# Gathering the rows of the last eight expert slots in three rounds: u, first half of v, second half of v

**Profile.** One profiled execution on the slowest core, in us unless ns is written; L12 is line 12 of the kernel. 1 busy time (PEld: TensorE's weight loads), 2 busy tenths in 40 slices (PEclk: granted clock), 3 DMA queues, 4 the chain that ended last, 5 costly groups with the idle time before them and its releaser, 6 DMA issues. The chain is left out here.

```text
span 949.6 us, 10175 instructions; the slowest of 8 cores (938.5 to 949.6 us)
## 1 busy us (share of the span) xinstructions
PE 793.4 (84%) x3092; PEld 519.4 (55%) x3092; DVE 569.4 (60%) x1011; ACT 303.4 (32%) x507; POOL 172.4 (18%) x169
## 2 busy tenths in 40 slices
PE   8998999999999989889975469677777777687687
PEld 6677788888888746556864224243342424232235
DVE  5476676675766636658856645455656556565454
ACT  7244431312313135688621202121121212132323
POOL 0305000000000000000003133243433333333230
PEclk9989999999999999999988678898888989778699
DMA  7703201101100579955998899999999999999991
GB/s 218 200 15 91 87 23 45 45 23 45 29 17 1 164 225 300 323 213 210 319 335 278 318 319 332 333 334 334 327 326 325 340 333 340 336 322 316 340 340 58
DMA packets 30806, 210.81 MB, mean 222 GB/s; under 512 B 4416, under 2 KB 6032, under 8 KB 10912
## 3 DMA queue, kind: packets, MB, share of 16 engines
q0 software_dynamic: 19200, 135.93, 43.1%
q1 hardware_dynamic: 11408, 74.23, 23.8%
q10 hardware_dynamic: 144, 0.00, 0.0%
HBM read 209.59 MB, written 0.55 MB: 221 GB/s over the span
## 5 line engine op out<-in xcount | busy, mean ns | idle before, releaser
L1690 PE MATMUL peer_expert_acc<-peer_rows,peer_diagonal 128*128 128x512 f32 x508 | 274.8, 702 | 120.0 <-ACT peer_diagonal L1764 120.0
L1622 POOL DMA_INDIRECT peer_rows<-in_peer_uv,peer_expert x128 | 146.2, 1142 | 674.4 <-DVE peer_expert L1835 409.3
L1690 PEld LDWEIGHTS peer_expert_acc<-peer_rows,peer_diagonal 128*128 128x128 f32 x508 | 111.9, 227 | 275.6 <-issue 275.6
L1887 DVE SCALAR_TENSOR_TENSOR peer_rows<-peer_rows,peer_h 128x1024 f32<-128x1024 f32 x128 | 154.8, 1226 | 122.1 <-DMA peer_rows<-in_peer_uv,peer_expert 119.6
L349 PE MATMUL banks<-split_input,prefix_w_hi 128*128 128x512 f32 x320 | 90.5, 403 | 3.5 <-DVE split_input L688 1.4
L349 PE MATMUL prefix_odd_banks<-split_input,prefix_w_hi 128*128 128x512 f32 x320 | 91.6, 408 | 0.0
L1759 ACT ACTIVATE peer_hidden<-peer_hidden 128x4 f32<-128x4 f32 (+1 forms) x38 | 7.8, 207 | 235.3 <-DVE peer_rows L1887 235.2
L735 DVE SCALAR_TENSOR_TENSOR prefix_conv<-prefix_padded,prefix_taps,prefix_conv 128x1024 f32<-128x1024 f32 x60 | 77.1, 1285 | 6.4 <-DVE prefix_padded_c L715 0.4
L349 PEld LDWEIGHTS banks<-split_input,prefix_w_hi 128*128 128x128 f32 x320 | 59.5, 188 | 20.5 <-issue 7.1
L349 PEld LDWEIGHTS prefix_odd_banks<-split_input,prefix_w_hi 128*128 128x128 f32 x320 | 60.5, 190 | 17.7 <-issue 3.9
L349 PE MATMUL banks<-split_input,prefix_w_lo 128*128 128x512 f32 x160 | 50.8, 398 | 0.0
(11 more groups left out here) (341 smaller groups left out, 1057.9 us busy)
## 6 DMA issues: line engine op xcount, KB each, us to landing
stream<-in_w_stream SPq DMA_DIRECT2D x25, 2048.0 KB, 12.6
prefix_w_raw<-in_w_xbc SPq DMA_DIRECT2D x24, 512.0 KB, 3.7
prefix_staging<-in_x_t SPq DMA_DIRECT2D x8, 512.0 KB, 6.5
peer_rows<-in_peer_uv,peer_expert POOLq DMA_INDIRECT x128, 10.7
halo_h<-in_x_t SPq DMA_DIRECT2D x1, 1024.0 KB, 11.6
bias<-scratch_rel_row POOLq DMA_DIRECT2D x1, 1024.0 KB, 9.2
experts_keys<-in_peer_keys SPq DMA_DIRECT2D x1, 1024.0 KB, 13.3
halo_h<-in_w_ple SPq DMA_DIRECT2D x1, 1024.0 KB, 11.6
```

Of the source, the lines that this page charges most:

```text
L1622: pool.indirect_dma_start(rows[:, r, :], None, a["peer_uv"], bass.IndirectOffsetOnAxis(ap=expert[:, slot:slot + 1], axis=0)).then_inc(gath ...
L1690: mm = pe.matmul(expert_acc[:, half, :], diagonal[:, slot % DIAGONALS, :], rows[:, slot % RING, D + half * HALF:D + (half + 1) * HALF], st ...
L1887: dve.scalar_tensor_tensor(out=u, in0=u, scalar=1.0, in1=h[:], op0=ALU.mult, op1=ALU.mult, accum_out=hidden[:, slot:slot + 1]).then_inc(do ...
```

**Timings so far.**

| | before |
|---|---|
| median of 3 runs | 958.79 us (954.05 to 965.14) |
| profiled execution, its own time | 951.17 us |
| its span, slowest core (core 7) | 949.6 us |
| spans of the 8 cores | 938.5 to 949.6 us |
| busy in the span: PE, DVE, ACT, POOL | 84%, 60%, 32%, 18% |
| DMA share of the core's 16 engines, 900 to 926 us | 0.99 |
| DMA share, 926 to 950 us | 0.14 |
| granted TensorE clock, 926 to 950 us | 0.99 |

**Reference program.**

```python
def peer(h, w_q, sub_keys, u_tab, v_tab):
    ...
    idx = i1 * PEER_N_KEYS + i2
    gate = jax.nn.softmax(sc, axis=-1)
    ...
        u = jnp.take(u_tab, ib, axis=0)
        act = jnp.einsum('thkd,td->thk', u, hb).astype(jnp.float32)
        act = (jax.nn.gelu(act) * gb).astype(hb.dtype)
        v = jnp.take(v_tab, ib, axis=0)
        return jnp.einsum('thk,thkd->td', act, v).astype(hb.dtype)
...
    x = x + peer(rms_norm(x, norm_ffn_g[i]), w_peer_q[i], peer_sub_keys[i], peer_u[i], peer_v[i])
    ple_gate = jax.nn.sigmoid(rms_norm(x, norm_ple_g[i]) @ w_ple_gate[i])
    x = x + ((p[i] @ w_ple[i]) * ple_gate).astype(x.dtype)
```

**Patch.** The rows of slots 120 to 127 (`LATE` on) are no longer gathered whole. The table is also addressed as rows of 1,024 and of 512 elements; three sets of indices (2e, 4e+2, 4e+3 for expert e) are made by VectorE. GpSimd issues eight gathers of u (4 KB per token), then eight of the first half of v, then eight of the second half (2 KB per token each). The u gathers wait for the dot product of the slot eight earlier, the first halves of v for its product. The last eight slots are in rounds of two. TensorE adds the first v halves of slots 120 to 125 and the second halves of 120 and 121; VectorE adds the others into x2, one half after the other. Transposes and gate products on the first half of x2 stand ahead of the transposes of the second. There are six diagonals in place of four. A square root of a constant is put on ScalarE ahead of the tail.

```diff
-        RING, QUAD, DIAGONALS = 8, 4, 4
-
-        ALONE = 2 * QUAD
+        RING, QUAD, DIAGONALS = 8, 4, 6
+
+        LATE = SLOTS - RING
+        V_BY_PE = {0: range(LATE, SLOTS - 2), 1: range(LATE, LATE + 2)}
...
-        ROUNDS = [range(n, n + QUAD) for n in range(0, SLOTS - ALONE, QUAD)] + [range(n, n + 1) for n in range(SLOTS - ALONE, SLOTS)]
+        ROUNDS = [range(n, n + QUAD) for n in range(0, LATE, QUAD)] + [range(n, n + 2) for n in range(LATE, SLOTS, 2)]
...
         def _(pool):
-            for slot in range(SLOTS):
+            for slot in range(LATE):
...
+            u_rows = a["peer_uv"].rearrange("n (s d) -> (n s) d", d=D)
+            v_rows = a["peer_uv"].rearrange("n (s d) -> (n s) d", d=HALF)
+            pool.wait_ge(late_routed, 1)
+            for r in range(RING):
+                pool.wait_ge(dotted, LATE - RING + r + 1)
+                pool.indirect_dma_start(rows[:, r, 0:D], None, u_rows, bass.IndirectOffsetOnAxis(ap=late[:, 0, r:r + 1], axis=0)
+                                        ).then_inc(gathered[r], 16)
+            for half in two:
+                for r in range(RING):
+                    if half == 0:
+                        pool.wait_ge(multiplied, LATE - RING + r + 1)
+                    pool.indirect_dma_start(rows[:, r, D + half * HALF:D + (half + 1) * HALF], None, v_rows,
+                                            bass.IndirectOffsetOnAxis(ap=late[:, 1 + half, r:r + 1], axis=0)
+                                            ).then_inc(v_gathered[half][r], 16)
...
+            def add_late(slot, half):
+
+                pe.wait_ge(diagonal_made, slot + 1)
+                pe.wait_ge(v_gathered[half][slot % RING], 16)
+                mm = pe.matmul(expert_acc[:, half, :], diagonal[:, slot % DIAGONALS, :],
+                               rows[:, slot % RING, D + half * HALF:D + (half + 1) * HALF],
+                               start=False, stop=(slot == V_BY_PE[half][-1]))
+                if slot == V_BY_PE[half][-1]:
+                    mm.then_inc(summed, 1)
...
             first, last = range(KD // 2), range(KD // 2, KD)
+            for slot in V_BY_PE[0]:
+                add_late(slot, 0)
+            add_late(LATE, 1)
             turn_x2(0)
-            turn_x2(1)
-            pe.wait_ge(gate_rest, len(PIECES))
+            add_late(LATE + 1, 1)
             pe.wait_ge(x_high, 1)
...
                 for k in first:
                     open_gate(part, k, x_lo)
+            turn_x2(1)
             pe.wait_ge(x_high, 2)
...
+            act.activation(x1_squares[:, 1:2], const.ones[:, 0:1], ACT.Sqrt)
+            act.wait_ge(turned, 1)
+            act.activation(x_hi[:, 0:KD // 2, :], turn[:, 0:KD // 2, :], ACT.Copy).then_inc(x_high, 1)
             act.wait_ge(x1_squared, 2)
             for half in two:
                 act.wait_ge(x2_made, half + 1)
                 square_half(x2, half, x2_squares).then_inc(x2_squared, 1)
+            act.wait_ge(turned, 2)
+            act.activation(x_hi[:, KD // 2:, :], turn[:, KD // 2:, :], ACT.Copy).then_inc(x_high, 1)
...
+                if head == PEER_HEADS - 1:
+                    link(*(dve.tensor_scalar(late_f[:, n, :], expert_f[:, TOP - RING:], float(wide), float(at), ALU.mult, ALU.add)
+                           for n, (wide, at) in enumerate(((2, 0), (4, 2), (4, 3)))))
+                    dve.tensor_copy(late[:], late_f[:]).then_inc(late_routed, 1)
...
+            def add_late(slot, half):
+
+                dve.wait_ge(v_gathered[half][slot % RING], 16)
+                part_cols = slice(half * HALF, (half + 1) * HALF)
+                so_far = x2[:, part_cols]
+                if slot == V_BY_PE[half][-1] + 1:
+                    dve.wait_ge(summed, half + 1)
+                    so_far = expert_acc[:, half, :]
+                ins = dve.scalar_tensor_tensor(out=x2[:, part_cols], in0=rows[:, slot % RING, D + half * HALF:D + (half + 1) * HALF],
+                                               scalar=active[:, slot:slot + 1], in1=so_far, op0=ALU.mult, op1=ALU.add)
...
+            dve.wait_ge(weighted, len(ROUNDS))
+            add_late(SLOTS - 2, 0)
+            add_late(SLOTS - 1, 0)
+            add_late(LATE + 2, 1)
+            add_late(LATE + 3, 1)
+            add_late(LATE + 4, 1)
+            keep_rest_of_x2(0)
+            add_late(LATE + 5, 1)
+            add_late(LATE + 6, 1)
+            add_late(LATE + 7, 1)
             dve.wait_ge(x2_squared, 2)
             make_mean(x2_squares, 1)
             dve.reciprocal(inverse[:, 1:2], mean[:, 1:2]).then_inc(x2_inverted, 1)
+            keep_rest_of_x2(1)
```

More of the change, by code:

```diff
@@ L1543, in peer_phase @@
         NEAR = TOP // 2
-        LAST = SLOTS - 1
-        ROUNDS = [range(n, n + QUAD) for n in range(0, SLOTS - ALONE, QUAD)] + [range(n, n + 1) for n in range(SLOTS - ALONE, SLOTS)]
+        ROUNDS = [range(n, n + QUAD) for n in range(0, LATE, QUAD)] + [range(n, n + 2) for n in range(LATE, SLOTS, 2)]
         ASKED = {(head - AHEAD) * TOP // QUAD: head for head in range(AHEAD, PEER_HEADS)}
@@ L1564, in peer_phase @@
         expert = sb("expert", [P, SLOTS], U32)
+        late_f, late = sb("late_f", [P, 3, RING]), sb("late", [P, 3, RING], U32)
         neg_top = sb("neg_top", [P, PEER_HEADS])
@@ L1585, in peer_phase @@
         gathered = [sem(f"gathered{r}") for r in range(RING)]
+        v_gathered = [[sem(f"v{half}_gathered{r}") for r in range(RING)] for half in two]
         (turned, turn_kept, queried, query_kept, scored, score_kept, inverted, rooted, root_ready, routed, topped, summed, gate_split, gate_rest, x_high, x_rest,
          exped, dotted, activated, weighted, diagonal_made, multiplied, ple_made, ple_kept, x2_made, x1_squared, x2_squared, x2_inverted,
-         x2_rooted, x2_root_ready, gate_made, opened, finished, chain) = (
+         x2_rooted, x2_root_ready, gate_made, opened, finished, late_routed, chain) = (
             sem(s) for s in (
@@ L1592, in peer_phase @@
                 "ple_made", "ple_kept", "x2_made", "x1_squared", "x2_squared", "x2_inverted", "x2_rooted", "x2_root_ready", "gate_made",
-                "opened", "finished", "chain"))
+                "opened", "finished", "late_routed", "chain"))
         block = ctx.enter_context(nc.Block())
@@ L1683, in _ @@
                     queries(ASKED[n])
-                for slot in slots[:LAST - slots[0]]:
+                if slots[0] >= LATE:
+                    break
+                for slot in slots:
                     if slot == TOP:
@@ L1691, in _ @@
                                        rows[:, slot % RING, D + half * HALF:D + (half + 1) * HALF],
[L1692 to L1696, removed]
+                                       start=False, stop=False)
+                    mm.then_inc(multiplied, 1)
                 if n in ASKED:
@@ L1699, in _ @@
             pe.wait_ge(ple_kept, 1)
+            pe.wait_ge(gate_rest, len(PIECES))
+            pe.wait_ge(score_kept, PEER_HEADS)
             first, last = range(KD // 2), range(KD // 2, KD)
+            for slot in V_BY_PE[0]:
+                add_late(slot, 0)
+            add_late(LATE, 1)
             turn_x2(0)
-            turn_x2(1)
-            pe.wait_ge(gate_rest, len(PIECES))
+            add_late(LATE + 1, 1)
             pe.wait_ge(x_high, 1)
-            pe.wait_ge(score_kept, PEER_HEADS)
             for part in range(len(GATE_PARTS)):
@@ L1760, in _ @@
                 act.wait_ge(weighted, n + 1)
-                for slot in slots[:LAST - first]:
+                for slot in slots:
+                    if slot > V_BY_PE[0][-1]:
+                        break
                     if slot >= DIAGONALS:
@@ L1893, in weigh, with keep_rest_of_x2 @@
                 dve.tensor_tensor(active[:, cols], hidden[:, cols], gate[:, cols], ALU.mult).then_inc(weighted, 1)
+            def add_late(slot, half):
[7 more added lines that the diff above has]
+                                               scalar=active[:, slot:slot + 1], in1=so_far, op0=ALU.mult, op1=ALU.add)
+                if slot < SLOTS - 1:
+                    link(ins)
+                else:
+                    ins.then_inc(x2_made, 1)
+            def keep_rest_of_x2(half):
+                blocks = slice(half * KD // 2, (half + 1) * KD // 2)
+                dve.wait_ge(x_high, half + 1)
+                dve.tensor_tensor(x_lo[:, blocks, :], turn[:, blocks, :], x_hi[:, blocks, :].bitcast(F32), ALU.subtract
+                                  ).then_inc(x_rest, 1)
             dve.wait_ge(x1_squared, 2)
```

**After the run.** Change in run time: +0.5%.

| | before | after |
|---|---|---|
| median, all runs | 953.31 us (34 runs) | 958.34 us (34 runs) |
| ratio after to before | | 1.005 (95% interval 1.0034 to 1.0066) |
| profiled execution, its own time | 951.17 us | 955.94 us |
| its span, slowest core | 949.6 us (core 7) | 954.4 us (core 3) |
| last weighing of four slots to the end, mean of 8 cores | 43.3 us | 45.1 us |

The kernel became slower by 0.5%, some 4.8 us; the forecast was 3.2 us faster. A few runs of both kernels lie 10 us and more above the rest; the ratios leave such disturbed runs out.

The account below looks back on a forecast made before the run. The prediction took gathered bytes, not issuing, to bound the end of the peer phase. From 958.8 us it took off 6.6 behind the last arrival and added 3.4 for smaller packets: 955.6 us, between 947 and 967.

Parts of the forecast that it names:

- what is left behind the last arrival: Tail after the last gathered row: work there was to fall from 16.2 us to 9.6, saving 6.6 us.
- small work: After the last arrival: an add (0.7 us), half the transposes, copy, squares and mean (2.4), and the subtraction (0.69).
- The first halves of the products run while v arrives: Gate products in the tail: only their second half, 5.8 us, was to remain after the last v arrival.
- The later arrival: Gathers of the last eight slots: smaller packets were to add up to 4.6 us on 8.4 MB, taken as 3.4.
- just inside the stream of bytes: GpSimd's issuing: at 1.21 us each, sixteen v gathers from about 907 were to end at 926.6 us, before the bytes.
- The sum: Whole kernel: 958.8 us before, less 6.6 behind the last arrival, plus 3.4 for smaller packets, gives 955.6 us.
- The rival in the prediction: GpSimd's issuing at 1.92 + 0.27 us per v gather: ends at 942.3, kernel 967.5 us; slower by over 1%: 0.27.

**Why the prediction was wrong.**

**The main cause of the slowdown.** The end no longer hangs on the last bytes but on the moment at which the first half of x2 can begin, and that moment comes too late. Times here count from VectorE's last weighing of four slots (its last `peer_active` of four columns), up to which both kernels do the same; the rest is called the tail. From VectorE's first add to x2 to the end it takes 22.5 us on most cores. To break even with a mean tail of 43.3 us the first add has to come 20.8 us after the last weighing of four slots; it came at 22.2 us on average. Three things make it late: v stands behind all eight u gathers, so TensorE's first product begins at 13.6 us; then six slots' products are done in a row, mostly at a granted clock of 0.5, after TensorE had idled for 4 to 7 us (14 matmuls in 8.24 us on core 4, 6.17 us where four unused products had kept TensorE busy to the last); and on some cores the gather of slot 126 lands only with the last bytes. With five of the six products left out and nothing else changed, the first add came 3.5 us earlier and the kernel took 951.8 us, level with before (ratio 0.9998); its mean tail was 43.1 us, and no core of its trace had a late gather. With the second halves not gathered it took 952.0. How much of the 5 us each of the three is worth was not separated.

**The step that failed: what is left behind the last arrival.** The prediction let the tail begin with the last arrival and left 3.8 us of small work and 5.8 us of gate products behind it, 9.6 us where 16.2 were. Measured on core 4 it is 7.1 us from the last bytes (930.7) to the second gate products (937.80), and 5.9 us for them, 13.0 us. The mis-sized term is the small work, 7.1 us for 3.8. The 3.3 us were missing since the adds of the second half start only after the first half is summed, transposed and slot 121 multiplied, and then take 6.0 us in a row (929.43 to 935.39), beside 5.9 us of gate products. "The first halves of the products run while v arrives" held for about 1.4 us (929.3 to 930.7). So the saving behind the last arrival was about 3.2 us, not 6.6.

**The later arrival: the size right, the reason wrong.** 3.4 us were taken for smaller packets. On core 4 the last bytes come 25.9 us after the last weighing of four slots, in place of 22.5, 3.4 us later. But the pieces of 2 KB a token were as fast as whole rows: from 10 to 15 us after the weighing the eight cores moved 341 GB/s on average in either kernel. It is the issuing: a gather of 0.26 MB each 1.25 us gives 210 GB/s. The prediction saw this price (1.21 us) and put the end of issuing at 926.6 us, "just inside the stream of bytes". On core 4 it ended at 928.5, and the DMA engines had run out of a backlog at about 920 us, ten microseconds before the last bytes. That 3.4 us was the size is luck.

These two cancel on core 4: its tail is 43.4 us, 43.1 before. What the prediction did not have at all makes the rest.

**The number.** That 955.6 us lies near the measured 958.3 is luck too. The sum started from 958.8 us, the median of three runs, while 34 runs of the kernel before have 953.3; from there the same terms give 950.1, and 958.3 is 8.2 us above it.

**Not in the sum: the slowest core.** The metric is the slowest of eight. In the changed kernel it lies 8.4 us over the mean of the cores, averaged over the executions; before, 5.4 to 6.1 on three chips. In the profile core 3 waited for a gather for 9.2 us, 4.3 us past TensorE's sum, and ended 4.1 us behind the next. With the second round of v held back until that gather had landed, the ratio fell from 1.0050 to 1.0019, the slowest core lay 5.8 us over the mean (the kernel before 5.4 on that chip), and no core waited so, nor did one where four unused products were added to the hold (16 cores in all). The two intervals overlap slightly (1.0034 to 1.0066 and 1.0002 to 1.0036), and the chip was another, so the size of this part is not sharp. In the changed kernel the mean tail is 1.8 us longer and the slowest core some 2.6 us further out (8.4 against 5.8): about half of the 4.8 us or somewhat more.

**The rival in the prediction** was issuing at 2.19 us a gather, with the end at 967.5 us. On core 3 an issue cost 1.2 to 1.7 us, and the sixteen v gathers took 20.7 us in all; on core 4 one cost 2.3 us and the sixteen 22.1. It had the right place and the wrong price. The time, 958.3 us, lies between the sum and this rival, for other reasons than either gave.

**What stays open.** Why a gather lands after a later one, and only with the last bytes; why only on cores with an odd number, 5 of 12; and whether the chip of the kernels with the hold would have shown it without. The Trainium skill says in "DMA: Bandwidth & Descriptors", "Two DMAs through the same engine are not ordered", that nothing orders transfers across the 16 engines and that only the full completion count says that data has landed. The trace agrees that order is not kept: slot 126's first half, issued at 914.54 us, was there at 930.4, the second half of slot 120, issued about 3 us later, before 926. Which engine was late is not in these rows. Nor is it shown why the first add came earlier (+20.2 us) with the second halves not gathered.

**What to carry to other kernels.**

Overlapping work with the last transfers pays only if the part that is to be hidden can begin well before the last bytes: work out when its own input is complete, and count from there to the end, not from the last arrival. Splitting transfers so that TensorE got nothing for 4 to 7 us cost it its clock here, just when its work came in a block. With eight cores judged by the slowest, look at the spread of the tails as well as their mean: here it was about half of the loss.

**What the hardware showed that was not expected.**

- Gathers of 2 KB a token ran as fast as gathers of 8 KB rows while the queue was full (341 GB/s on average over eight cores in the same five microseconds of either kernel); without a backlog it was GpSimd's 1.25 us an issue that limited them, to 210 GB/s.
- A gather could take 15.9 us where its like took 6.5, and land after one that was issued later, on 5 of 24 cores, all odd; the wait then always ended with the last of all gathers (+25.4 to +26.2 us).
- The granted clock was 0.50 to 0.55 in the first 4 us of products after TensorE had idled for 4 to 7 us. It was 1.00 on four of eight cores where unused products had filled the gap, and 0.57 to 0.64 on the other four, where 2.8 to 3.8 us of idling were left. The executions of that kernel lay 6 us apart in two groups. The trace of the upper group has late gathers on its two slowest cores, but an execution of 954.1 us had two as well, one of them on a core that reached its tail early; so a late gather alone does not part the groups.
